# Repeated, unread TensorE products at the two wide norms of a two-layer backbone, and shift rows made amid the second layer's units

### What is the reference?

```python
def rms_norm(x, g):
    y = xf * lax.rsqrt(jnp.mean(xf * xf, axis=-1, keepdims=True) + NORM_EPS)
    return (y * g.astype(jnp.float32)).astype(x.dtype)

def modulate(h, shift, scale):
    return h * (1.0 + scale) + shift
...
    for l in range(DEPTH):
        sh1, sc1, g1, sh2, sc2, g2 = jnp.split((silu_c @ ada_w[l] + ada_b[l])[:, None, :], ADA_CHUNKS, axis=-1)
        h = modulate(rms_norm(x, norm1_g[l]), sh1, sc1)        # layer 1: n10
        hc = modulate(rms_norm(xc, norm1_g[l]), csh1, csc1)
        y, yc = mixer(h, hc, ...)                              # even_mixer, odd_mixer
        x = x + g1 * y
        x = x + g2 * channel_mix(modulate(rms_norm(x, norm2_g[l]), sh2, sc2))   # layer 0: n01
        ...                                                    # the same for xc in layer 0
```

### Which lines change?

A function `keep_busy` issues products of 128x128 by 128x512 on data that is at hand (`fsa`), into a bank that nobody reads. `norm_pe` issues them at four places: ahead of each of the two sums, after the sums, and after the inverse roots have been spread. The shift rows and the router's product leave the place ahead of `n10`: the router's product is made after unit 5 of layer 1, and the eight shift rows in pairs after units 7, 8, 9 and 10; ScalarE copies them out after units 6, 9 and 11. The bank of the router's product and its columns change, and so do the banks of the shift rows.

```diff
@@ ScalarE, head of layer 1
-                if c == 0:
-                    act.wait_ge(sb_mm, 1)
-                    for hh in range(2):
-                        act.activation(shift_b[:, hh * 512:(hh + 1) * 512], ps[2 + hh][:, :], ACT.Copy).then_inc(sb_rd, 1)
-                    act.activation(ro[:, 7, 1, :], ps[6][:, NE:2 * NE], ACT.Copy).then_inc(sb_rd, 1)
-            store = proj_act("L1")
+
+            def between(x):
+                if x not in (6, 9, 11):
+                    return
+                i = (6, 9, 11).index(x)
+                act.wait_ge(sb_mm, i + 1)
+                if i == 0:
+                    act.activation(ro[:, 7, 1, :], ps[6][:, 0:NE], ACT.Copy).then_inc(sb_rd, 1)
+                else:
+                    act.activation(shift_b[:, (i - 1) * 512:i * 512], ps[8 - i][:, :], ACT.Copy).then_inc(sb_rd, 1)
+
+            store = proj_act("L1", between)
@@ TensorE
-            def norm_pe(nm, nth):
+            def keep_busy(n, bank):
+
+                for _ in range(n):
+                    pe.matmul(ps[bank][:, :], fsa[:, 0, 0:P], fsa[:, 0, 0:512], start=True, stop=True)
+
+            def norm_pe(nm, nth, bank, fill):
 
                 s = norm[nm]
                 for i in range(2):
+                    keep_busy(fill[i], bank)
                     pe.wait_ge(s["square"], i + 1)
                     for t in range(4):
                         ins = pe.matmul(ps[6][:, t:t + 1], sq[i][:, t * P:(t + 1) * P], ones[:, 0:1],
                                         start=(i == t == 0), stop=(i == 1 and t == 3))
                 ins.then_inc(s["summed"], 1)
+                keep_busy(fill[2], bank)
                 pe.wait_ge(n_inv, nth)
                 for t in range(4):
                     ins = pe.matmul(ps[7][:, t * P:(t + 1) * P], rs8[:, 0, t:t + 1].to_broadcast([P, P]), ident,
                                     start=True, stop=True)
                 ins.then_inc(n_rows, 1)
+                keep_busy(fill[3], bank)
@@ TensorE, end of the attention of layer 0
-            norm_pe("n01", 1)
+            pe.wait_ge(f_hi, 1)
+            norm_pe("n01", 1, 4, (0, 4, 3, 9))
@@ TensorE, head of layer 1
-            pe.wait_ge(take_rd, 20)
-            for k in range(KT):
-                row = ada[:, 1, 24 + k, 0:1].to_broadcast([P, P])
-                pe.matmul(ps[2 + k // 4][:, (k % 4) * P:(k % 4 + 1) * P], row, ident, start=True, stop=True)
-                ins = pe.matmul(ps[6][:, NE:2 * NE], row, rtr[:, k, :], start=(k == 0), stop=(k == KT - 1))
-            ins.then_inc(sb_mm, 1)
-            norm_pe("n10", 2)
+            norm_pe("n10", 2, 0, (0, 8, 3, 5))
 
             def between(x):
-                if x == 1:
-                    pe.wait_ge(sb_rd, 3)
+
+                def shift_of(k):
+                    return ada[:, 1, 24 + k, 0:1].to_broadcast([P, P])
+
+                if x == 5:
+                    pe.wait_ge(take_rd, 20)
+                    for k in range(KT):
+                        ins = pe.matmul(ps[6][:, 0:NE], shift_of(k), rtr[:, k, :], start=(k == 0), stop=(k == KT - 1))
+                    ins.then_inc(sb_mm, 1)
+                if x in (7, 8, 9, 10):
+                    i = (7, 8, 9, 10).index(x)
+                    if i == 2:
+                        pe.wait_ge(sb_rd, 1)
+                    for k in (2 * i, 2 * i + 1):
+                        ins = pe.matmul(ps[7 - k // 4][:, (k % 4) * P:(k % 4 + 1) * P], shift_of(k), ident,
+                                        start=True, stop=True)
+                    if i in (1, 3):
+                        ins.then_inc(sb_mm, 1)
```

### Where does the old version spend its time?

How to read it: one execution, slowest core, us unless ns; L and a number is a source line. 1 busy time by engine, 2 the same in 40 slices (tenths; PEclk the granted TensorE clock), 3 DMA queues, 4 the chain that set the end, 5 groups by cost and what they waited for, 6 DMA issues and landing times.

```text
span 1904.2 us, 24959 instructions
## 1 busy us (share of the span) xinstructions
PE 1821.7 (96%) x8768; PEld 1454.5 (76%) x8768; DVE 1362.4 (72%) x1739; ACT 1120.9 (59%) x1530; POOL 178.7 (9%) x253
## 2 busy tenths in 40 slices
PE   5999989999999999899899999999999999999999
PEld 2777657788888878457788888888888888888877
DVE  2533586677544554352799898998989999899897
ACT  3423484422222223274588888877777788777784
POOL 0105331011001100531100000000000000000110
PEclk8999999899999998999899999999999999999999
DMA  9354401597555441130599999999999999999995
GB/s 356 111 177 151 149 1 54 189 307 268 175 177 177 160 165 49 45 133 1 207 384 365 382 387 372 388 367 379 378 360 387 381 383 393 354 388 385 383 358 203
DMA packets 234931, 496.40 MB, mean 261 GB/s; under 512 B 6128, under 2 KB 44016, under 8 KB 234864
## 3 DMA queue, kind: packets, MB, share of 16 engines
q1 hardware_dynamic: 231328, 488.53, 70.3%
q0 software_dynamic: 1920, 5.77, 0.9%
q10 hardware_dynamic: 1616, 1.22, 0.2%
HBM read 475.05 MB, written 20.45 MB: 260 GB/s over the span
## 4 chain that ended last, share of the span: by engine, by line
PE 74%; DMA 8%; DVE 7%; ACT 5%; issue 4%; POOL 1%; SPq 1%; DVEq 0%; ACTq 0%; POOLq 0%
PE ps L2333 7%; PE ps L2335 7%; PE ps L2334 7%; DMA ring<-in_moe_w 7%; PE ps L2156 6%; PE ps L2158 6%; PE ps L2157 6%; PE ps L2347 4%; PE ps L2345 4%; PE ps L2346 4%; DVE wlo L1738 3%; PE ps L1955 2%; PE ps L1957 2%; PE ps L1956 2%; PE ps L2011 2%
## 5 line engine op out<-in xcount | busy, mean ns | idle before, releaser
L1738 DVE TENSOR_TENSOR wlo<-ring,whi 128x1024 fp32r<-128x1024 f32 x672 | 794.1, 1225 | 92.5 <-ACT whi L1247 83.8
L1247 ACT ACTIVATE whi<-ring 128x1024 fp32r<-128x1024 f32 x672 | 687.4, 1056 | 190.8 <-DMA ring<-in_moe_w 101.3
L2333 PE MATMUL ps<-whi,xgr 128*128 128x512 f32 x896 | 354.4, 396 | 1.5 <-DVE xgr L1816 1.5
L2335 PE MATMUL ps<-whi,xgr 128*128 128x512 f32 x896 | 350.1, 391 | 0.0
L2334 PE MATMUL ps<-wlo,xgr 128*128 128x512 f32 x896 | 349.5, 390 | 0.0
L2335 PEld LDWEIGHTS ps<-whi,xgr 128*128 128x128 f32 x896 | 168.6, 188 | 36.0
L2333 PEld LDWEIGHTS ps<-whi,xgr 128*128 128x128 f32 x896 | 168.9, 188 | 35.1 <-issue 1.7
L2334 PEld LDWEIGHTS ps<-wlo,xgr 128*128 128x128 f32 x896 | 169.0, 189 | 33.8
L1170 ACT ACTIVATE fsa<-ring 128x1024 fp32r<-128x1024 f32 (+2 forms) x73 | 68.6, 941 | 183.8 <-PE ps L2158 182.0
L2345 PE MATMUL ps<-whi,hidr 128*128 128x512 f32 x448 | 175.9, 393 | 0.0
L2347 PE MATMUL ps<-whi,hidr 128*128 128x512 f32 x448 | 174.6, 390 | 0.0
(11 more groups left out here) (320 smaller groups left out, 2782.8 us busy)
## 6 DMA issues: line engine op xcount, KB each, us to landing
ring<-in_moe_w SPq DMA_DIRECT2D x168, 2048.0 KB, 9.8
ring<-in_ada_w SPq DMA_DIRECT2D x24, 2048.0 KB, 8.3
ring<-in_ev_w_in SPq DMA_DIRECT2D x6, 2048.0 KB, 8.1
ring<-in_ffn_w_gate SPq DMA_DIRECT2D x11, 1024.0 KB, 6.0
ring<-in_ffn_w_up SPq DMA_DIRECT2D x11, 1024.0 KB, 8.6
expert_tokens<-scr SPq DMA_DIRECT2D x4, 1536.0 KB, 14.7
ring<-in_ffn_w_down SPq DMA_DIRECT2D x4, 1536.0 KB, 6.7
ring<-in_ffn_w_down SPq DMA_DIRECT2D x4, 1280.0 KB, 5.7
```

The source lines that it names most:

```text
L1247: act.activation(whi[:, u % URING, :], mslot[(u // 4) % MRING][:, (u % 4) * UNIT:(u % 4 + 1) * UNIT], ACT.Copy).then_inc(m_hi, 1)
L1738: dve.tensor_tensor(wlo[:, u % URING, :], mslot[(u // 4) % MRING][:, (u % 4) * UNIT:(u % 4 + 1) * UNIT], whi[:, u % URING, :].bitcast(F32) ...
L2333: pe.matmul(bank[:, :], xgr[:, 0, kk, :], hi[:, ws], start=(kk == 0), stop=False)
L2335: ins = pe.matmul(bank[:, :], xgr[:, 1, kk, :], hi[:, ws], start=False, stop=(kk == KT - 1))
```

### How fast was the old version?

| what | value |
|---|---|
| median of 3 runs | 1904.73 us (1902.7 to 1905.35) |
| the profiled execution's own time | 1905.98 us |
| its span | 1904.2 us |
| TensorE (PE) busy | 1821.7 us, 96% |
| VectorE (DVE) busy | 1362.4 us, 72% |
| ScalarE (ACT) busy | 1120.9 us, 59% |
| mean granted TensorE clock | 0.982 of full speed |
| chain that ended last | PE 74%, DMA 8%, DVE 7%, ACT 5%, issue 4% |

### Faster or slower?

The edit hardly moved the run time (-0.35%).

| | before | after |
|---|---|---|
| median of 20 runs | 1901.89 us (1898.59 to 1908.77) | 1896.12 us (1892.08 to 1900.9) |
| ratio to before | | 0.9965, 95% interval 0.9956 to 0.9974 |
| profiled execution: its time, its span | 1905.98 us, 1904.2 us | 1897.58 us, 1895.5 us |
| mean granted TensorE clock | 0.982 | 0.990 |

The change makes the kernel faster by 0.35%, 5.8 us between the medians and 6.7 us by the ratio, whose interval is 4.9 to 8.4 us. The 20 runs of the kernel before have a lower median than the three runs that the prediction started from (1904.73 us).

The account below looks back on a forecast made before the run. TensorE was taken to bound the kernel on both sides of each norm. The first norm's 3.6 us and the second's 5.5, net 4.2 after 1.3 for moved rows, sum to 7.8 us: 1897 us, between 1893.5 and 1902.5.

Parts of the forecast that it names:

- The first norm: Norm before layer 0's gate products: repeats hold the clock, saving 2.8 and 1.1 us less 0.3, 3.6 us in all.
- fourteen gate products: Behind the first norm: at full clock each takes 0.23 us instead of 0.43, saving 2.8 us.
- the spreading of the roots: At the first norm: spreading the inverse roots falls from 2.09 us to about 1.0, saving 1.1 us.
- repeats that overrun: At the first norm: repeats that run a little past their wait give back about 0.3 us.
- TensorE has no wait in the layer 0 products or in the experts: Ground for TensorE bounding both sides of each norm: what a norm gives back should reach the end.
- The second norm: Norm between layer 0 and layer 1: 1.9, 1.1 and 2.5 us saved, 5.5 us; net 4.2 after the moved rows.
- sums that no longer wait behind the shift rows: At the second norm: sums and repeats end near 744.6 us instead of 746.5, saving 1.9 us.
- the two first units: Behind the second norm: their 32 passes take 4.7 us at full clock instead of 7.19, saving 2.5 us.
- TensorE goes nearly idle and the clock falls for that: At each norm: TensorE goes nearly idle and the granted clock falls to 0.50, its lower level.
- The 1.3 us for the moved rows: Layer 1's units: shift-row pairs after units 7 and 8 return about 1.3 us on the chain, behind the GpSimd wait.
- The rival forecast: Both norms: repeats too sparse between one-column sums, clock falls anyway, 1905 us; no separate chance, "same" got 0.17.

### Why was the prediction right, and where its terms were off?

**The main cause is the granted TensorE clock at the two norms.** The change was forecast to take 7.8 us from 1904.7 us; it took 5.8 us between the medians of 20 runs (1901.89 to 1896.12 us) and 6.7 us by their ratio, 0.9965. The repeats put into the kernel before, with the shift rows left where they were, gave 7.1 us (ratio 0.9968, interval 0.9955 to 0.998). The shift rows moved without any repeats gave 0.9993, interval 0.9981 to 1.0005: nothing that can be told from noise. The trace before already held the mechanism at the first norm: TensorE busy for 2.67 of five microseconds, the granted clock at 0.50, that is its 1.2 GHz level, and the products behind the wait at 0.43 us instead of 0.23. In the changed kernel the same window has TensorE busy for 4.73 us at a granted clock of 1.00, and the products are at 0.23. The Trainium skill, "TensorE: Matmul & The Clock Gate", section "What's actually happening", has a gate with two levels, 1.2 and 2.4 GHz, set by how busy TensorE was lately; the trace agrees on the levels, with 0.50 and 1.00. By the two formulas for an isolated gap in its section "Back-to-back issue gap", 512-column products would be 0.427 us apart at the low level and 0.216 at the high one (estimates), and for a sustained stream of weight loads and products that section has 0.131 us. The trace, which is such a stream, has 0.43 and 0.23, and the measured ones count.

**The first norm was sized rightly.** Forecast: 2.8 us from fourteen gate products at the full clock and 1.1 us from the spreading of the roots, less 0.3 for repeats that overrun, 3.6 us in all. Measured from the end of the attention's output products: first gate product 0.9 us sooner, fifteenth 3.6 us sooner. The repeats at this norm alone made the kernel 3.1 us faster (ratio 0.9985, interval 0.9974 to 0.9996). Nothing was given back in layer 0: from the fifteenth gate product to the end of layer 0 the kernel with that norm changed alone took 379.1 us against 380.8 before. The ground that the prediction gave for this, that TensorE has no wait in the layer 0 products or in the experts, is not what the trace shows: before and after, its products wait 4.0 us for GpSimd in layer 0, and in the experts 7.0 us for VectorE before and 9.5 and 4.9 us in the two traces of the changed kernel.

**The second norm was sized rightly against one trace, and that trace overstated it.** Forecast: 5.5 us, namely 1.9 from sums that no longer wait behind the shift rows, 1.1 from the spreading and 2.5 from the two first units. From the end of layer 0 to the first unit of 512 columns the two traces have 16.71 and 11.00 us, which is 5.7. But in another execution with the old code at this norm (the kernel with repeats at the first norm only) it took 15.42 us: the sums were 0.5 us and the spreading 0.9 us shorter, as the clock fell at the end of the spreading (1.17 us) and not ahead of it (2.09 us). Against that one the gain is 4.4 us. The changed kernel took 11.00 and 10.99 us in two traces. The step that failed is the silent one: that the moment at which the clock falls in the old code is the same in each execution. The same page says in the section named first, of the start of a kernel, that the number of slow products varies between runs of one kernel; the traces agree for the middle of one: at the head of layer 1's attention the granted clock was 0.91 in one execution of the changed kernel and 1.00 in the other.

A second step failed here: that TensorE goes nearly idle and the clock falls for that. At this norm the old code had TensorE busy with the shift rows and then with the sums until 746.5 us. These are the windows of the kernel before (TensorE's busy time comes first after the width, the granted clock is the third number from the end):

```profile
740.00:745.00 5.00, 5.00 (x44) 4.88 (x43) 1.57 (x3) 0.91 (x2) 0.00 (x0) 1.00 0.08 30
745.00:750.00 5.00, 3.60 (x18) 3.22 (x17) 0.97 (x4) 0.60 (x2) 0.00 (x0) 0.54 0.00 0
```

From 745 to 746 us alone the clock is 0.69 with TensorE shown as busy throughout, so it fell during the one-column sums and ahead of the wait. With the repeats alone put into the kernel before, the same rows and sums ran with the clock at 1.00, although no repeat of this norm comes ahead of them. So the repeats behind the sums cannot be what held it until then; that it fell during the sums is one more thing that differed between executions.

**The 1.3 us for the moved rows did not come back.** The two pairs of shift rows that were to cost this stand on the chain as forecast, 0.85 and 0.45 us. The prediction took it off as a net cost. Yet from the end of unit 5 to the attention the changed kernel takes 46.45 and 46.24 us against 46.66 before. With the rows moved, two other kernels took 45.09 and 45.07 us there; with the rows in the old place, two took 45.99 and 46.75. The clock falls in this stretch too, in the waits for GpSimd. In the traces at 45.1 us the products there ran at full clock (the turn took 0.64 to 0.66 us, against 1.1 where it was low). In the changed kernel the clock was low for about 3.4 us there and before for about 6.8 (estimates from the windows), and the turns and unit products around the rows took 4.45 us instead of 6.0, which pays for the 1.3 us of the rows. With the rows in the old place the three traces have 6.8, 3.4 and 6.8 us at the low level, with the rows moved the four have 3.4, 3.4, none and none. That the moved products themselves shorten the fall fits this, but it was not isolated. As a net cost this term of the forecast was wrong by its whole size: it left out what the clock does in that stretch.

**The rival forecast, that the clock falls despite the repeats, did not happen** with the full number: the granted clock was 1.00 from 345 to 360 us and from 735 to 750 us, over both norms. With half of them it fell at the first norm for a while, the spreading took 1.79 us and the stretch 0.6 us more; at the second it stayed up, and the stretch was 0.7 us shorter, as fewer repeats overran. The two nearly cancel: ratio 0.9963 against 0.9965.

**Why the medians show less than the two norms.** The first and second norm together give 9.3 us between the two traces, and 8.0 us against the old code's shorter stretch. The medians show 5.8 and the ratio 6.7. So the forecast of 7.8 us came near in part by luck: the second norm was taken from a trace with a long stretch, 1.1 us too much against the shorter one, and the 1.3 us taken off for the moved rows was too much as well.

The two profiled spans differ by 8.7 us. The profiled execution before was itself a long one, 4.1 us above its median (1905.98 against 1901.89 us), the one after 1.5 us above its own (1897.58 against 1896.12 us), so this pair of traces shows 2.6 us more than the medians do. Over 28 executions of the kernel before the mean granted clock ran from 0.981 (1907.76 us) to 0.987 (1900.73 us) with 0.985 as the median; the profiled one had 0.982.

Other stretches differ as well. The rest of layer 0 took 380.8 us before and 379.2 after, the 1.7 us of a short fall of the clock, of which this window of the kernel before is the record:

```profile
685.00:695.00 10.00, 8.99 (x36) 7.40 (x37) 5.66 (x8) 0.89 (x2) 0.86 (x1) 0.83 0.00 0
```

Of seven traces four have about 380.8 us there and three 379.1. The two kernels that got repeats but kept the shift rows in their place (repeats at both norms, and at the first alone) are alike up to the second norm, and they took 380.7 and 379.1 us, so it differs between executions of the same code. But all three traces at 379.1 have the full repeats at the first norm, and that these do not make it likelier is not shown. From the attention to the experts one trace of the changed kernel took 1.4 us more than before, with a granted clock of 0.91 at the attention's head, and the second, with 1.00 there, 0.6 us more. The experts' stretch ran from 965.2 to 969.5 us over seven traces of the same code; the shortest has the shortest waits of TensorE for VectorE in it (4.9 us) and the longest the longest (9.5 us). Such differences are as large as the terms of the sum, and where the 1 to 2 us lie that separate the 8.0 us of the two norms from the 5.8 and 6.7 us measured stays open.

### What carries over to other kernels?

Where TensorE waits in the middle of a chain that it bounds, price the wait with what follows it: here the products behind each wait lost 2.6 to 2.7 us to the lower clock and the small ones within it about 1 us. A handful of products that nobody reads, issued into a free bank and ended about when the wait ends, took that cost away (by themselves 7.1 us of 1902 between the medians, 6.1 by the ratio). Give them no more than the wait holds, as each that overruns costs 0.23 us on the chain (eight took 1.97 us where four took 1.05); half of them did as well here. And take the size of such an effect from several traces, since the clock fell at another moment in each here.

### What was not expected of the hardware?

The old code at the second norm took 16.71 us in one execution and 15.42 in another, and layer 0 behind the first norm 380.7 or 379.1 us in two kernels that are alike up to there; what differs in the traces is when the granted clock is low. In the kernel before it fell to 0.50 at the second norm while TensorE was shown as busy with one-column sums. And small products moved amid waits left a stretch no longer than before (46.45 and 46.24 us against 46.66), though they stand on its chain with 1.3 us.
